# A reordered weight stream in a fused DiT block: the gate third of the modulation moves from TensorE to VectorE, latent pieces wait for their chunk, x loads first and is normed once

## The diff under test

1. The 32 gate units are no longer read by TensorE. VectorE accumulates each k tile's 128x512 weights times the SiLU column of the own token (`gate_mac`, two multiply-accumulates for one unit), and `row_out` sums over partitions with a column of ones.
2. The stream's order: ckv units stand inside the chunk's shift and scale units, gate chunk 0 is beside ckv 7, gate chunks 1 to 3 are spread three by three among ks and vs, and the `ga` units move from between vs to behind qs.
3. Pieces of the ckv product run once their chunk's h is there (`piece_step`), 12 for one chunk, spread over the following units. All kv units share the two `w` buffers; `w_ckv` goes.
4. x is loaded ahead of the stream with 4 units between, the 16 small constants become 7 loads, most behind x. x is multiplied by rstd in a stage of its own (`xn`) ahead of the scale, and `h` keeps only the scale and shift.

```diff
 STREAM = []
-for _n in range(4):
-    if _n > 1:
-        STREAM += [("ckv", 0, 2 * _n - 3)]
-    STREAM += [("shift", _n, a) for a in range(8)]
-    if _n:
-        STREAM += [("ckv", 0, 2 * _n - 2)]
-    STREAM += [("scale", _n, a) for a in range(8)]
-for _n in range(3):
-    STREAM += [("ckv", 0, 5 + _n)] + [("gate", _n, a) for a in range(8) if _n < 2]
-STREAM += [("cq", 0, a) for a in range(2)] + [("kpe", 0, 0)] + [("cq", 0, a) for a in range(2, 8)]
+for _n in range(5):
+    for a in range(8):
+        STREAM += [("shift", _n, a) if _n < 4 else ("gate", 0, a)]
+        if _n and a == 5:
+            STREAM += [("ckv", 0, 2 * _n - 1)]
+    for a in range(8 * (_n < 4)):
+        STREAM += [("ckv", 0, 2 * _n)] * (a == 6) + [("scale", _n, a)]
+STREAM += [("kpe", 0, 0)] + [("cq", 0, a) for a in range(8)]
 for _n in range(8):
     STREAM += [("ks", 0, _n) if _n < 4 else ("vs", 0, _n - 4)]
-    STREAM += [(("gb", "ga")[_n // 4], _n // 2 % 2, 4 * (_n % 2) + a) for a in range(4)]
-    if 4 <= _n < 7:
-        STREAM += [("uq", _n - 4, a) for a in range(2)]
-for _kind, _chunks, _units in (("qs", range(2), 8), ("mg", range(8), 8), ("wb", range(4), 4), ("wa", range(4), 4),
-                               ("wo", range(4), 8)):
+    for a in range(3):
+        STREAM += [("gate", (3 * _n + a) // 8 + 1, (3 * _n + a) % 8)]
+        _b = 3 * _n - 6 - _n // 5 + a
+        STREAM += [("gb", _b // 8, _b % 8)] if 0 <= _b < (8, 16)[_n // 5] else []
+    if _n > 4:
+        STREAM += [("uq", _n - 5, a) for a in range(2)]
+for _kind, _chunks, _units in (("qs", range(2), 8), ("ga", range(2), 8), ("mg", range(8), 8), ("wb", range(4), 4),
+                               ("wa", range(4), 4), ("wo", range(4), 8)):
     for c in _chunks:
         STREAM += [(_kind, c, a) for a in range(_units)]
-        if _kind == "mg" and c in (3, 6):
-            STREAM += [("gate", 2 + (c > 3), a) for a in range(8)]
...
+def piece_step(i):
+    n, j = i // 12, i % 12
+    return last_unit("scale", n) + (4 + j if n == 3 else 4 + j * 13 // 8 if j < 8 else 18)
...
 for _k in range(KT):
-    plan(_k // 2, "square", _k)
-plan(11, "rms")
+    plan(_k // 4, "square", _k)
+plan(5, "rms")
+for _k in range(KT):
+    plan(8 + _k // 4, "xn", _k)
...
-            return w_ckv[:, :, :] if is_pieced(u) else w[:, W_NO[u] % WS, :, :]
+            return w[:, KV_NO[u] % WS, :, :]
...
             sp.dma_start(cT, ins["cT"]).then_inc(c_in, 16)
-            for u in range(3):
-                load(u)
+            sp.dma_start(columns, ins["columns"]).then_inc(c_in, 16)
             for g in range(4):
                 ks = slice(4 * g, 4 * g + 4)
                 sp.dma_start(x_main[:, ks, :], ins["x_main"][:, ks, :]).then_inc(x_in[g], 16)
                 sp.dma_start(x_rest[:, ks, :], ins["x_rest"][:, ks, :]).then_inc(x_in[g], 16)
-                load(3 + 2 * g)
-                load(4 + 2 * g)
-                for dst, name in consts[4 * g:4 * g + 4]:
+                load(g)
+            for u in range(4, RAWS):
+                load(u)
+                if u - 4 < 6:
...
+                    elif stage == "xn":
+                        if i == 0:
+                            dve.wait_ge(x_rstd, 3)
+                        tt(x_main[:, i, :], x_main[:, i, :], rstd[:, REST:TOK], ALU.mult).then_inc(x_normed, 1)
+                    elif stage == "gate_mac":
+                        _, c, a = STREAM[i]
+                        acc = ada_rows[:, ROW_NO["gate", c] % 2, :]
+                        dve.wait_ge(raw_full[i % RAWS], 16 * (i // RAWS + 1))
+                        if a == 0:
+                            dve.wait_ge(col_ready, ROW_NO["gate", c] - 1)
+                            n = edge(ts(acc, raw[:, i % RAWS, 0:N], silu_c[:, 0, 0:1], None, ALU.mult))
+                        else:
+                            n = edge(stt(acc, raw[:, i % RAWS, 0:N], silu_c[:, 2 * a, 0:1], acc, ALU.mult, ALU.add))
+                        after(n)
+                        ins_ = stt(acc, raw[:, i % RAWS, N:UNIT], silu_c[:, 2 * a + 1, 0:1], acc, ALU.mult, ALU.add).then_inc(gate_used, 1)
+                        dve.wait_ge(gate_used, GATE_NO[i] + 1)
...
                     elif stage == "h":
                         if i % 4 == 0:
-                            dve.wait_ge(x_rstd, 3)
+                            dve.wait_ge(x_normed, i + 4)
                             dve.wait_ge(scale_ready, i // 4 + 1)
-                        n = edge(tt(x_main[:, i, :], x_main[:, i, :], rstd[:, REST:TOK], ALU.mult))
-                        after(n)
```

More of the change, by code:

```diff
@@ L89, in is_kv, with is_gate @@
     return STREAM[u][0] in KV_KINDS
-def is_pieced(u):
-    return STREAM[u][0] == "ckv" and STREAM[u][2] < PIECED
+def is_gate(u):
+    return STREAM[u][0] == "gate"
 KV_NO = [sum(is_kv(v) for v in range(u)) for u in range(U_END)]
-W_NO = [sum(is_kv(v) and not is_pieced(v) for v in range(u)) for u in range(U_END)]
-PLAIN_NO = [sum(not is_kv(v) for v in range(u)) for u in range(U_END)]
-CHUNKS = [x[:2] for x in STREAM if x[2] == 0 and x[0] not in KV_KINDS + ("uq",)]
+GATE_NO = [sum(is_gate(v) for v in range(u)) for u in range(U_END)]
+PLAIN_NO = [sum(not is_kv(v) and not is_gate(v) for v in range(u)) for u in range(U_END)]
+CHUNKS = [x[:2] for x in STREAM if x[0] not in KV_KINDS + ("uq",) and x[2] == (7 if x[0] == "gate" else 0)]
 CHUNK_NO = {x: i for i, x in enumerate(CHUNKS)}
@@ L123, in plan @@
         steps.setdefault(at, []).append((stage, i))
+def piece_step(i):
+    n, j = i // 12, i % 12
+    return last_unit("scale", n) + (4 + j if n == 3 else 4 + j * 13 // 8 if j < 8 else 18)
 for _k in range(KT):
-    plan(_k // 2, "square", _k)
-plan(11, "rms")
[L131 to L138, removed]
-for _i in range(3):
[L140 to L143, removed]
+    plan(_k // 4, "square", _k)
+plan(5, "rms")
+plan(12, "consts")
+for _i in range(3):
+    plan(6, "rstd", _i)
+for _k in range(KT):
+    plan(8 + _k // 4, "xn", _k)
+for _i in range(PIECES * 8):
+    if _i % 12 != 8 or _i == 44:
+        plan(piece_step(_i), "ckv_piece", _i)
+    else:
+        plan(piece_step(_i), "ckv_piece", _i)
+        plan(piece_step(_i), "row_out", ROW_NO["scale", _i // 12 + 1])
+plan(last_unit("scale", 0) + 1, "row_out", ROW_NO["scale", 0])
 for _x in CHUNKS:
     _l = last_unit(*_x)
-    if _x == ("scale", 3):
+    if _x[0] in ("shift", "scale"):
         plan(_l, "row", ROW_NO[_x])
+    if _x[0] == "shift":
         plan(_l + 1, "row_out", ROW_NO[_x])
-    elif _x[0] in ("shift", "scale", "gate"):
-        plan(_l, "row", ROW_NO[_x], act=1)
-        plan(_l + 3, "row_out", ROW_NO[_x], dve=1)
+    elif _x[0] == "gate":
+        plan(_l + 2, "row_out", ROW_NO[_x])
     elif _x[0] in ("gb", "ga", "mg"):
@@ L159 @@
 for _n in range(4):
-    _l = last_unit("scale", _n)
+    _l = last_unit("scale", _n) + 1
+    plan(AT["ckv", 0, 2 * _n], "split", AT["ckv", 0, 2 * _n])
+    plan(_l, "h", 4 * _n)
     for _k in range(4):
[L162 to L175, removed]
-for _t in range(6):
[L177 to L184, removed]
+        if _k < 3:
+            plan(_l + _k, "h", 4 * _n + _k + 1)
+        plan(_l + _k, "h_lo", 4 * _n + _k)
+    plan(AT["ckv", 0, 2 * _n + 1], "split", AT["ckv", 0, 2 * _n + 1])
+for _u in range(U_END):
+    if is_gate(_u):
+        plan(_u, "gate_mac", _u)
+    elif is_kv(_u) and STREAM[_u][0] != "ckv":
+        plan(max(v for v in range(_u) if is_kv(v)) + 1 if STREAM[_u][2] or STREAM[_u][0] == "vs" else _u - 3 * (STREAM[_u][0] == "ks"), "split", _u)
+_l = piece_step(PIECES * 8 - 1)
+for _t in range(6):
+    plan(_l + _t // 3, "ckv_out", _t, act=1)
+plan(_l + 3, "ckv_rstd")
+plan(_l + 4, "ckv_norm")
+_l = AT["ks", 0, 0]
+for _i in range(3):
+    plan(_l - 1, "kpe_piece", _i)
+_l += 1
 plan(_l, "kpe_out")
@@ L190 @@
 plan(_l + 2, "cq_norm", dve=1)
-plan(_l + 8, "cq_T", act=1, dve=2)
+plan(_l + 7, "cq_T", act=1, dve=2)
 _l = AT["ks", 0, 3]
@@ L196 @@
 plan(AT["vs", 0, 3], "v_out", act=1)
[L197 to L201, removed]
+Q0 = AT["qs", 0, 0]
+plan(Q0 + 1, "v_T", 0, act=1, dve=1)
+plan(Q0 + 3, "v_T", 1, act=1, dve=1)
+for _r, _s in enumerate((6, 8, 10, 18)):
+    plan(Q0 + _s, "ckv_F", _r, act=1, dve=1)
 for _j in range(3):
     plan(last_unit("uq", _j), "uq_out", _j, act=1, dve=1)
-plan(T0 + 2, "qpe_rope")
-plan(T0 + 5, "qn_T", dve=1)
-plan(T0 + 6, "qpe_T", act=1, dve=1)
+plan(Q0 + 1, "qpe_rope")
+plan(Q0 + 4, "qn_T", dve=1)
+plan(Q0 + 5, "qpe_T", act=1, dve=1)
 for _i in range(PAIRS):
-    plan(T0 + 14 + 2 * _i, "qabs", _i, act=1, dve=1)
+    plan(Q0 + 10 + 2 * _i, "qabs", _i, act=1, dve=1)
 for _c in range(2):
@@ L213 @@
 for _t in range(SWA_TILES):
-    _s = T0 + 21 + 8 * (_t // 2) + 3 * (_t % 2)
+    _s = Q0 + 15 + 8 * (_t // 2) + 3 * (_t % 2)
     if _t % 2 == 0:
@@ L222 @@
 for _i in range(PAIRS):
-    _s = T0 + 57 + 6 * _i
+    _s = Q0 + 48 + 6 * _i
     plan(_s, "mla_scores", _i, act=2, dve=1)
@@ L229 @@
 for _r in range(RT):
-    plan(_s + 12 + 5 * _r, "mla_values", _r, act=1)
-_s += 12 + 5 * RT
```

(140 more changed lines are left out.)

23 lines of the change are left out of this document (9 added, 14 removed).

## What the kernel has to compute

```python
D_MODEL, SEQ, CTX_LEN = 2048, 512, 256          # all float32, one layer
shift, scale, gate = split((silu(c) @ w_ada + b_ada), 3)      # w_ada: 2048 x 6144
shift_c, scale_c, _ = split(silu(c_ctx) @ w_ada + b_ada, 3)
h   = rmsnorm(x, norm_g) * (1 + scale) + shift                # 512 x 2048
h_c = rmsnorm(ctx, norm_g) * (1 + scale_c) + shift_c          # 256 x 2048
# z = h @ w_in + b_in, w_in: 2048 x 8768, split into
# c_q 512, c_kv 512, k_pe 64, gate_a 1024, q_s 1024, k_s 256, v_s 256, gate_b 1024, mg_a 2048, mg_b 2048
a = mla_attention(rmsnorm(c_q) @ w_uq, rmsnorm(c_kv) @ w_ukv, k_pe)   # latent + context keys
b = windowed_attention_with_sink(q_s, k_s, v_s)                       # |i-j| <= 128, + context
y = sigmoid(mg_a) * ((a * silu(gate_a)) @ w_ba) + sigmoid(mg_b) * ((b * silu(gate_b)) @ w_bb)
out = rmsnorm(x + gate * (y @ w_out), final_g)                # gate is used only here
```

## Baseline

| | before |
|---|---|
| median, 3 runs | 605.79 us |
| profiled execution / span of its slowest core | 603.65 / 602.1 us |
| PE, DVE, ACT, POOL busy | 488.2, 250.1, 123.7, 71.3 us |
| moved by DMA | 175.00 MB, mean 291 GB/s |
| chain that ended last: PE, DMA, SP queue, DVE | 58%, 18%, 7%, 6% |

### Profiler output for the unedited kernel

How to read it: one execution, slowest core, us unless ns; L and a number is a source line. 1 busy time by engine, 2 the same in 40 slices (tenths; PEclk the granted TensorE clock), 3 DMA queues, 4 the chain that set the end, 5 groups by cost and what they waited for, 6 DMA issues and landing times.

```text
span 602.1 us, 8110 instructions; the slowest of 8 cores (594.4 to 602.1 us)
## 1 busy us (share of the span) xinstructions
PE 488.2 (81%) x2608; PEld 262.6 (44%) x2608; DVE 250.1 (42%) x412; ACT 123.7 (21%) x240; POOL 71.3 (12%) x69
## 2 busy tenths in 40 slices
PE   1123668889989899999997899989999999987672
PEld 0001124445555577776673455445555555421110
DVE  1342443442535243335243656766326315563213
ACT  1332221221232221320112224322213100000001
POOL 0000143452535211210110000000000000000000
PEclk9999869999899899999999999979999999999997
DMA  8999999899858974776999989999878999999991
GB/s 219 292 306 333 327 319 302 271 272 291 289 176 262 337 241 154 266 260 218 295 338 313 347 294 322 339 361 312 298 278 287 325 342 329 302 341 334 337 348 45
DMA packets 49047, 175.00 MB, mean 291 GB/s; under 512 B 6640, under 2 KB 7024, under 8 KB 48112
## 3 DMA queue, kind: packets, MB, share of 16 engines
q1 hardware_dynamic: 47360, 167.28, 83.3%
q10 hardware_dynamic: 1648, 7.21, 4.2%
HBM read 173.95 MB, written 0.52 MB: 290 GB/s over the span
## 4 chain that ended last, share of the span: by engine, by line
PE 58%; DMA 18%; SPq 7%; DVE 6%; issue 4%; ACT 4%; POOL 2%; DVEq 0%; ACTq 0%; POOLq 0%
PE ps L552 17%; DMA raw<-in_stream 15%; PE ps L575 11%; PE ps L600 5%; PE ps L536 4%; PE ps L601 4%; PE ps L653 3%; PE ps L664 3%; DMA q_g<-in_q_g 3%; SPq L491 3%; SPq L475 2%; PE ps L588 2%; POOL w_ckv L506 2%; PE ps L713 2%; SPq L487 1%
## 5 line engine op out<-in xcount | busy, mean ns | idle before, releaser
L552 PE MATMUL ps<-raw,own 128*64 128x512 f32 x480 | 117.2, 614 | 0.0
L536 PE MATMUL ps<-raw,small 128*2 128x512 f32 x384 | 57.0, 682 | 53.1 <-DMA raw<-in_stream 53.1
L552 PEld LDWEIGHTS ps<-raw,own 128*64 128x64 f32 x480 | 30.1, 138 | 49.3 <-issue 47.0
L552 PE MATMUL ps<-raw,m_F 128*64 128x512 f32 x128 | 34.5, 610 | 14.1 <-DMA raw<-in_stream 13.7
L536 PEld LDWEIGHTS ps<-raw,small 128*2 128x2 f32 x384 | 6.1, 82 | 81.2 <-issue 80.9
L575 PE MATMUL ps<-w_ckv,main_hi 128*128 128x512 f32 x120 | 40.3, 417 | 0.0
L600 PE MATMUL ps<-main_hi,w 128*128 128x320 f32 x128 | 37.7, 317 | 0.0
L601 PE MATMUL ps<-main_hi,w 128*128 128x256 f32 x128 | 35.0, 281 | 0.0
L506 POOL TENSOR_TENSOR w<-raw,w 128x448 fp32r<-128x448 f32 x11 | 18.5, 1679 | 100.2 <-ACT w L837 100.2
L575 PEld LDWEIGHTS ps<-w_ckv,main_hi 128*128 128x128 f32 x120 | 22.2, 195 | 13.5 <-issue 9.3
L512 POOL TENSOR_TENSOR x_rest<-x_rest,rstd 128x128 f32<-128x128 f32 x16 | 16.3, 1021 | 86.8 <-DVE small L1115 86.8
(11 more groups left out here) (242 smaller groups left out, 811.5 us busy)
## 6 DMA issues: line engine op xcount, KB each, us to landing
raw<-in_stream SPq DMA_DIRECT2D x303, 512.0 KB, 8.9
x_main<-in_x_main SPq DMA_DIRECT2D x4, 1280.0 KB, 14.4
w_uk<-in_w_uk ACTq DMA_DIRECT2D x1, 2048.0 KB, 11.8
w_uv<-in_w_uv ACTq DMA_DIRECT2D x1, 2048.0 KB, 12.5
bias_bc<-in_bias_bc ACTq DMA_DIRECT2D x15, 128.0 KB, 6.7
x_rest<-in_x_rest SPq DMA_DIRECT2D x4, 256.0 KB, 18.6
x_own<-in_x_own ACTq DMA_DIRECT2D x1, 512.0 KB, 9.6
fin_g<-in_final_g ACTq DMA_DIRECT2D x1, 512.0 KB, 12.4
```

The source lines that it names most:

```text
L536: ins_ = mm(ps[row:row + 2, bank, :], silu_c[:, k, :], raw[:, (u - 1 + k % 4 // 2) % RAWS, k % 2 * N:k % 2 * N + N], start=k < 4, stop=k > ...
L552: ins_ = mm(ps[row:row + OWN, bank, :], tokens[:, k, :], raw[:, u % RAWS, k % 2 * N:k % 2 * N + N], start=k < 2, stop=k >= 2 * UNITS_OF[ki ...
```

## Forecast, written ahead of the run

TensorE and the stream were taken to bound the kernel in turn. The savings summed to 52 us, of which about 32 us were counted on because the stream becomes the limit: 574 us, range 558 to 591.

## On the chip

The edit cost 2.7% of the run time.

The changed kernel takes 620.12 us (median of 4, 616.73 to 623.52) against 604.52 us (median of 4): ratio 1.0266, 95% interval 1.0183 to 1.0349. It is slower by 2.7%, and the interval leaves anything from 1.8% to 3.5% open. In some executions the cores of a die get a lower TensorE clock than the others; ratios leave the executions out in which that set one die clearly apart, so they can differ from a quotient of medians.

The account below looks back on a forecast made before the run.

Parts of the forecast that it names:

- VectorE has room: On VectorE, 64 operations of about 840 ns, 54 us, fit, though with little room: it was busy about 35 to 40%.
- the early start: At the start, ckv pieces begin near 60 us instead of 83.63 us, some 21 us sooner, by bytes at 320 GB/s.
- the 19 us of PE time: On TensorE, moving 32 gate units off it removes 16 pairs of 1.20 us, 19 us.
- Two buffers for the split weights save about 12 us: In the ckv chain, two buffers hide most of each w_ckv refill, perhaps 2 us for each of six units.
- the stream would become the limit: In the freed stretch with 24 gate units among ks and vs, more than 330 GB/s is asked, cutting the win.
- The slower outcome that the prediction named: Multiply-accumulates waiting for their unit delay ks and vs splits on VectorE: 40 us lost against 32 won, 614 us; slower 0.06.
- The second half takes what it took: Behind vs the same 160 units remain, with ga in place of gate, so its time should stay unchanged.

## Afterwards

### Why the prediction was wrong

The forecast was 574 us, the measured median 620.12 us. **The main cause is the gate product on VectorE**: with the gate units read by nobody the changed kernel kept its order and took 596.25 us (ratio to before 0.9823 and not 1.0266, 27 us), and with only the rest of the change (x first, ckv pieces held back, gates on TensorE in their old places) it was faster, ratio 0.9729 over the two executions without a lowered clock on one die (587.0 and 592.51 us; the median of all six is 598.72 us, against 606.25 for the kernel before beside it). Giving that kernel's gate units to VectorE took it to 1.0223. The step of the prediction that turned the sign is "VectorE has room"; two more terms of its sum, the early start and the 19 us of PE time, were too large.

- **The ckv product starts near 60 us.** Failed in size. It started at 76.0 us on core 5, against 83.6: 7.6 us and not 21; core for core the gain was 0.3 to 10.5 us. The sum counted bytes only. Once the mean squares are there, VectorE must take reciprocals and norm sixteen tiles of x before it makes the first h. Timeline of VectorE in the changed kernel, core 3:

```profile
45.62 4.98 DVE L1114 RECIPROCAL rstd<-rstd 128x256 f32<-128x256 f32 x3 [6.03 <-ACT rstd L871]
50.70 3.81 DVE L1118 TENSOR_TENSOR x_main<-x_main,rstd 128x640 f32<-128x640 f32 x4
54.55 0.17 DVE L1143 TENSOR_TENSOR small<-ps,small 128x8 f32<-128x8 f32 x1
54.63 11.82 DVE L1118 TENSOR_TENSOR x_main<-x_main,rstd 128x640 f32<-128x640 f32 x12
...
68.58 1.71 DVE L1154 TENSOR_SCALAR x_main<-x_main,small 128x384 f32<-128x384 f32 x4
```

From 45.62 to 68.58 us VectorE has no pause, and the norming takes 15.8 us of it.

- **Two buffers for the split weights save about 12 us.** Not isolated by any run. The whole front gave 16 us (ratio 0.9729). A part of it is the start of ckv, 5 to 11 us sooner core for core; another is a tighter ckv stage, where the kernel with the gates on TensorE was 30.00 of 30 us busy between 150 and 180 us against 25.78 before.
- **Taking the gates off TensorE wins 19 us.** Failed: no run shows a win (without the rest of the new order it was not tried). TensorE's busy time on core 5 fell by 2.6 us only (488.2 to 485.6), as the matmuls that were left ran longer at a lower clock. With the gates unread ks and vs ended at 275 us, 20 us before the kernel with gates on TensorE, yet its ratio was no better (0.9823 against 0.9729): behind vs the stream moved 327 GB/s and TensorE waited for it. That the stream would become the limit was foreseen; that it takes the whole 19 us was not.
- **VectorE has room for 54 us more.** Failed, and this turned the sign: a cost put at nothing was 27 us. The time of the 64 operations was priced about rightly (54 us forecast, VectorE 49 us busier), but the room was judged by a share over 90 us. VectorE serves in order: between the last h tile and the split of the last ckv weight unit stood six of them, and TensorE idled 8.2 us. With the operations cut to 8 columns all four chunks gave back 22 us, chunk 0 alone about 16 us, chunks 1 to 3 alone about 12 us. The slower outcome that the prediction named (614 us) had the right engine and the right reason, service in order, but put it on ks and vs alone and on operations that wait for their unit. What cost was mostly the operations' own duration (about 22 of 27 us), and unit for unit chunk 0, beside the last ckv unit, was four times as dear. The Trainium skill, TensorE: Matmul & The Clock Gate, section "Architectural detail: the array is 16× 32×32, not 1× 128×128", calls VectorE's queue strictly first in, first out; the timeline agrees: the low half of that weight unit, whose high half was done at 165.96 us, started at 173.86, behind six operations.
- **The second half takes what it took.** Failed. On core 5, without stretches at 0.81, attention scores of the window began at 353.9 us against 356.8, so most of the 20 us by which vs ended earlier (297.5 against 317.3) were gone by then. TensorE had that lead, the stream only about half of it. The mean rates from the start, kernel before and then changed kernel, core 5, give 80.7 MB moved by 297.8 us before and 84.3 MB in the changed kernel, which is 11 us of stream at 330 GB/s, and by 420 us 120.5 and 121.0 MB. At the end of its vs, 317.3 us, the kernel before had moved 87.3 MB, 3 MB or 9 us more than the changed kernel at the end of its own:

```profile
0.00:297.80 297.80, 224.97 (x1234) 134.17 (x1236) 110.45 (x164) 70.57 (x142) 69.56 (x68) 0.95 0.84 271
0.00:317.30 317.30, 244.47 (x1360) 148.85 (x1361) 118.28 (x177) 73.18 (x146) 71.28 (x69) 0.96 0.85 275
0.00:420.00 420.00, 336.17 (x1867) 195.30 (x1868) 181.32 (x298) 104.14 (x204) 71.28 (x69) 0.96 0.88 287
```

```profile
0.00:297.80 297.80, 227.32 (x1234) 146.41 (x1234) 155.30 (x224) 71.12 (x141) 63.80 (x69) 0.91 0.87 283
0.00:420.00 420.00, 333.36 (x1774) 201.97 (x1776) 223.03 (x352) 103.77 (x203) 63.80 (x69) 0.91 0.88 288
```

That half of the lead was only a ring with fewer loaded units in it, and the same 160 units were still to come. From 300 to 360 us PE was 21.97 and 25.75 of 30 us busy at a granted clock of 0.83 and 0.72. That is a mean of the levels 2.4 and 1.2 GHz, and it follows stretches in which TensorE waited for the stream. In it 32 of the 64 matmuls that make `q_abs` from `w_uk` took a mean of 424 ns on core 5 against 277 before. Over its whole span core 5 had a mean granted clock of 0.927 and not 0.966; if only the two levels came, that is an estimate of 88 us at 1.2 GHz against 41. On core 3 a further level came, 0.81 through 360 to 420 us.

The cores without that third level (core 5: 603.1 us against 602.1) show the change as no gain. The four cores of its die, all without it, had a median of 608.9 us against 598.2 before, so most of the 2.7% is there without it; the other die, which had it, was some 5 us longer (median 613.5). The same holds of the 27 us: between cores without that level the gate product costs 21 us (608.9 against 588.0).

### What to carry to other kernels

Work moved to an engine with spare time costs what stands behind it in that engine's order. Look for the one product that the critical engine waits for next, and keep long operations out of the stretch before it; a share of busy time over the stage does not show this. A lead of TensorE is kept only as far as the stream has it too: here 20 us at the end of vs were 11 us of the stream. And test a bundle part by part: here a front worth some 16 us was buried under a move that cost 27.

### What the runs showed of the hardware

- A granted clock of 0.81, besides 1.0 and 0.5, came in the changed kernel (cores 0 to 3, 124 to 135 us) and was absent in the profiled execution before. It is not the change's own: in three other executions of the kernel before (651.61 to 657.06 us) the cores of one die had a mean of 0.81 to 0.83 over the whole span. With the front alone and the gates on TensorE it held on cores 6 and 7 (595.1 and 596.7 us) and not on cores 4 and 5 of the same die (582.9 and 585.5). The Trainium skill, TensorE: Matmul & The Clock Gate, section "Seeing it yourself", states a peak-current limit at 13/16 of the clock for a whole die; the level agrees (0.81), the reach does not: here two of a die's four cores had it in this execution. What sets it off was not tried.
- TensorE starved by the stream pays twice. The q_abs matmuls (128x64) took 277 ns at the full clock (kernel before) and 424 ns in the stretch of 320 to 350 us, where TensorE had waited before. Changed kernel, core 5:

```profile
L794 PE MATMUL ps<-qn_F,w_uk 128*128 128x64 f32 x32 | 7.3, 424 | 2.1 <-DVE ckv_F_lo L1212 2.1
```

- A wait list names who released a slot, not what the slot's wait costs: the stream queue waited for VectorE 76.4 us with whole operations and 58.2 us with narrow ones (cores 5 and 6), while the kernel got 22 us faster by its ratio.
